# Constants as bf16 pairs on the hardware queue, a buffer of its own for the sample's transposed input, one constant operation in another form

### Which function is being tuned?

```python
def ab_layer(h, ...):                     # layer 0
    z = rms_norm(h, norm_g) @ w_in
    a_q, a_k, a_v, a_g, b_qkv, b_g, b_beta, b_alpha = split_cols(z, AB_WIDTHS)
    ...                                   # q, k by head: rms_norm
    o_a = swa_prompt(q, k, v, sinks)      # or swa_sample, with cached keys and values
    c, new_hist = causal_conv(b_qkv, conv_hist, conv_w)      # 4 taps, SiLU
    ...
    o_b, s_new = gated_delta_rule(bq, bk, bv, beta, g, s0, chunk)
    o_b = rms_norm(o_b, o_norm).reshape(Bn, T, B_WIDTH) * silu(b_g)
    return h + concatenate([o_a * silu(a_g), o_b], -1) @ w_out, ...

def gated_delta_rule(q, k, v, beta, g, s0, chunk):
    G = cumsum(g)                         # and exponentials of G, of its end and of norms
    ...

def pool_layer(h, ...):                   # layer 1: means over 2, 4, 8, 16 positions
    ...
```

### What does the change do?

The bf16 constants (cb, sbc_, kqc) are rounded to bf16 on the way into the program's inputs, two to an fp32 word, and loaded without a cast by SyncE: cb's first part right after par, and kqc, the prompt's bias and sbc_ between the cached keys (LI.5) and the convolution history (LI.4). GpSimd loads the cached values in one DMA in place of four. The transposed input of tile 0 gets the buffer xTs. One tensor_scalar in DY3 becomes a scalar_tensor_tensor with a constant tensor. The step SW is cut in parts that follow each other in the same order.

```diff
 # ORDER_POOL
-LD.5 LD.7 NA.0 LD.0 LD.12 LD.13 LD.14 LD.1 LD.2 NA.1 LD.6 LD.3 LD.8 LD.4 NA.2 ... LD.9 LD.10 ... CB.0.2.1 LD.11 KD.0.0
+LD.5 LD.7 NA.0 LD.0 LD.13 LD.1 LD.2 NA.1 LD.6 LD.3 LD.8 LD.4 NA.2 ... LD.9 LD.10 ... CB.0.2.1 KD.0.0
 # ORDER_SP
-LI.0 LI.3 LI.7 LI.1 LI.2 LI.6 LI.5 LI.4 NA.1 NA.3 NA.2 LI.8
+LI.0 LI.3 LI.9 LI.7 LI.1 LI.2 LI.6 LI.5 LI.10 LI.11 LI.12 LI.4 NA.1 NA.3 NA.2 LI.8
 # host, constants
+def _bits(a):
+    u = np.ascontiguousarray(a, np.float32).view(np.uint32)
+    h = ((u + np.uint32(0x7FFF) + ((u >> np.uint32(16)) & np.uint32(1))) >> np.uint32(16)).astype(np.uint16)
+    return h.view(np.float32)
-    return dict(cf=cf, cb=cb, sf=sf, sbc_=sb, bnd=bb, kqc=kqc.reshape(6, NKQ).astype(np.float32))
+    return dict(cf=cf, cb=_bits(cb), sf=sf, sbc_=_bits(sb), bnd=bb, kqc=_bits(kqc.reshape(6, NKQ)))
 # buffers
-cb = T("cb", [128, 768], BF16)
+cbf = T("cbf", [128, 384]); cb = cbf[:].bitcast(BF16)
+xTs = T("xTs", [128, 8, 64], BF16)
-half = T("half", [128, 11])
+half = T("half", [128, 19])
 def xT0(t):
-    return XT[unit(t) % 2][:, :, 3 + 128 * ti(t):3 + 128 * ti(t) + size(t)]
+    return XT[unit(t) % 2][:, :, 3 + 128 * ti(t):3 + 128 * ti(t) + size(t)] if t else xTs[:]
 # VectorE, NB
-if u > 1:
+if u > 2:
     on.wait_ge(pe_g, n_g(tiles(u - 2)[-1], 1))
-if u > 2:
     on.wait_ge(pool_ha, u - 2)
 # VectorE, DY3
-on.at(e.tensor_scalar(out=E[:, :, 8:12], in0=lnk[0:NT, 0:nt, :], scalar1=0.5, scalar2=-math.log(2.0), op0=ALU.mult, op1=ALU.add)).then_inc(dve_tv)
+on.at(e.scalar_tensor_tensor(out=E[:, :, 8:12], in0=lnk[0:NT, 0:nt, :], scalar=0.5, in1=half[0:NT, 11:11 + 4 * nt].rearrange("p (a h) -> p a h", a=nt), op0=ALU.mult, op1=ALU.subtract)).then_inc(dve_tv)
 # GpSimd, LD.8 (LD.11, LD.12 and LD.14 are gone)
-e.dma_start(out=SB, in_=sbc_d).then_inc(ld_sk, 16)
 e.dma_start(out=kTc, in_=ckt...).then_inc(ld_sk, 16)
-for s in range(4):
-    e.dma_start(out=vca[:, s, :, 0:64], in_=cv[:, s * 128:(s + 1) * 128]...).then_inc(ld_sk, 16)
+e.dma_start(out=vca[:, :, :, 0:64]..., in_=cv...).then_inc(ld_sk, 16)
 # GpSimd, start
+on.at(e.memset(half[:, 11:19], math.log(2.0))).then_inc(pool_set)
 # SyncE, LI
+elif k == 9:
+    e.dma_start(out=cbf[:], in_=cb_d[:, 0:384]).then_inc(ld_cb, 16)
+elif k == 10:
+    on.wait_ge(pool_set, 12)
+    for g, kT in enumerate((kTa[:].bitcast(F32), EA[:, 9522:9714]...)):
+        r = slice(64 - 64 * g, 67 - 64 * g)
+        e.dma_start(out=qTg[g][:].bitcast(F32)[r, :, :], in_=kqc_d[3 * g:3 * g + 3, 0:256]...).then_inc(ld_kc, 16)
+        e.dma_start(out=kT[r, :, :], in_=kqc_d[3 * g:3 * g + 3, 256:NKQ // 2]...).then_inc(ld_kc, 16)
+elif k == 11:
+    e.dma_start(out=EA[:, 9010:9522], in_=cb_d[:, 384:NCB // 2]).then_inc(ld_kc, 16)
+elif k == 12:
+    e.dma_start(out=Woab[:, 1672:1672 + NSB].bitcast(F32), in_=sbc_d).then_inc(ld_kc, 16)
```

More of the change, by code:

```diff
@@ L54 @@
 AV.1.0:4 PC.2.0.3:2 LR.0.2:5 PQ.4:0 LX.0.2:34 PC.2.1.0:5 AV.1.1:3 LR.0.4:1 PC.2.1.1:2 LX.0.4:16 AS.2.0.0:1 AC.0:6 LR.0.8:7 PK.4:4
-LX.0.8:33 DT.1.0:7 DW.0.0:3 AS.2.0.1:5 DT.1.1:7 AV.2.0:5 PC.2.1.2:2 PC.2.1.3:1 G.2.0:0 PC.2.2.0:5 DY2.1:7 G.1.1:6 SW:24 DV.1:1 AS.2.1.0:3
+LX.0.8:33 DT.1.0:7 DW.0.0:3 AS.2.0.1:5 DT.1.1:7 AV.2.0:5 PC.2.1.2:2 PC.2.1.3:1 G.2.0:0 PC.2.2.0:5 DY2.1:7 G.1.1:6 SW.0:24 SW.1:24 SW.2:24 SW.3:24 DV.1:1 AS.2.1.0:3
 DG.1.0:7 PC.2.2.1:3 DG.1.1:0 SK.0:6 DK.1.0:12 NB.5:7 G.2.1:4 AS.2.1.1:3 PC.2.2.2:0 PC.2.2.3:5 AT.3:1 DK.1.1:76 PQ.5:2 SK.1:3 AS.3.0.0:7
@@ L112 @@
 CB.1.2.0 CA.1.2.3 AT.1 G.0.1 NB.5 G.1.0 CB.1.2.1 NA.6 CA.2.0.0 PQ.3 CA.2.0.1 AS.1.0.0 AS.1.1.0 PK.3 AT.2 CA.2.0.2 CA.2.0.3 CB.2.0.0 LX.0.2
-NB.6 LX.0.4 CA.2.1.0 CA.2.1.1 PQ.4 CB.2.0.1 LX.0.8 PK.4 DT.1.0 AS.2.0.0 AS.2.0.1 DT.1.1 CB.2.1.0 DY1.1 CA.2.1.2 CA.2.1.3 G.2.0 SW DY3.1
+NB.6 LX.0.4 CA.2.1.0 CA.2.1.1 PQ.4 CB.2.0.1 LX.0.8 PK.4 DT.1.0 AS.2.0.0 AS.2.0.1 DT.1.1 CB.2.1.0 DY1.1 CA.2.1.2 CA.2.1.3 G.2.0 SW.0 SW.1 SW.2 SW.3 SW.4 DY3.1
 G.1.1 AS.2.1.0 CA.2.2.0 CB.2.1.1 CA.2.2.1 DG.1.0 NA.7 DG.1.1 CA.2.2.2 CA.2.2.3 AT.3 AS.2.1.1 CB.2.2.0 AS.3.0.0 AS.3.0.1 AS.3.1.0 G.2.1
@@ L152 @@
 TP.2.0.0.0 TP.2.0.0.1 TP.2.0.0.2 PK.3 AV.1.0 LR.0.2 TP.2.0.1.0 TP.2.0.1.1 TP.2.0.1.2 LR.0.4 PN.3 AV.1.1 LR.0.8 TP.2.1.0.0 TP.2.1.0.1
-TP.2.1.0.2 DT.1.0 PK.4 AC.0 DT.1.1 DY1.1 PN.4 AV.2.0 DY2.1 TP.2.1.1.0 TP.2.1.1.1 TP.2.1.1.2 SW DY3.1 G.2.0 DV.1 DG.1.0 G.1.1 TP.2.2.0.0
+TP.2.1.0.2 DT.1.0 PK.4 AC.0 DT.1.1 DY1.1 PN.4 AV.2.0 DY2.1 TP.2.1.1.0 TP.2.1.1.1 TP.2.1.1.2 SW.0 SW.1 SW.2 SW.3 SW.4 DY3.1 G.2.0 DV.1 DG.1.0 G.1.1 TP.2.2.0.0
 TP.2.2.0.1 TP.2.2.0.2 DK.1.0 DG.1.1 SK.0 NB.5 TP.2.2.1.0 DK.1.1 TP.2.2.1.1 TP.2.2.1.2 SK.1 L1.1 G.2.1 NB.6 LR.1.2 SK.2 AV.2.1 PK.5 AC.1
@@ L188 @@
 ORDER_POOL = """
[L189 to L200, removed]
+LD.5 LD.7 NA.0 LD.0 LD.13 LD.1 LD.2 NA.1 LD.6 LD.3 LD.8 LD.4 NA.2 HO.0.0 CB.0.0.0 CB.0.0.1 PK.0 CB.1.0.0 HA.2 MZ HO.0.1 PK.1 CB.1.0.1 CB.0.1.0 NA.3 CB.0.1.1 PK.2 CB.1.1.0 LD.9 LD.10 HO.0.2 CB.1.1.1 CB.0.2.0 NA.4 DY3.0 CB.0.2.1 KD.0.0 DK.0.0 CB.1.2.0 NA.5 L1.0 CB.1.2.1 NA.6 PK.3 CB.2.0.0 HA.3 CB.2.0.1 PK.4 CB.2.1.0 SW.0 SW.1 SW.2 SW.3 SK.0 DY3.1 CB.2.1.1 KD.1.0 NA.7 SK.1 DK.1.0 DK.1.1 SK.2 CB.2.2.0 L1.1 SK.3 PK.5 CB.2.2.1 NA.8 KD.1.1 CB.3.0.0 CB.3.0.1 ON.0.0 PK.6 CB.3.1.0 HA.4 SA.1.0 CB.3.1.1 DY3.2 WO SA.1.1 CB.3.2.0 DK.2.0 DK.2.1 L1.2 CB.3.2.1 PK.7 NA.9 HA.5 CB.4.0.0 KD.2.0 CB.4.0.1 SA.2.0 CB.4.1.0 PK.8 NA.10 CB.4.1.1 CB.4.2.0 ON.1.0 KD.2.1 ON.1.1 CB.4.2.1 CB.5.0.0 CB.5.0.1 PK.9 NA.11 DY3.3 NA.12 KD.3.0 HA.6 DK.3.0 DK.3.1 L1.3 SA.2.1 CB.5.1.0 CB.5.1.1 NA.13 CB.5.2.0 NA.14 PK.10 CB.5.2.1 KD.3.1 CB.6.0.0 CB.6.0.1 PK.11 CB.6.1.0 WL.8 CB.6.1.1 DY3.4 KD.4.0 CB.6.2.0 HA.7 PK.12 NA.15 CB.6.2.1 DK.4.0 DK.4.1 L1.4 PK.13 CB.7.0.0 ON.2.0 CB.7.0.1 NA.16 CB.7.1.0 HA.8 KD.4.1 CB.7.1.1 ON.2.1 PK.14 CB.7.2.0 CB.7.2.1 WL.0 SA.3.0 CB.8.0.0 PK.15 WL.3 CB.8.0.1 PK.16 CB.8.1.0 SA.3.1 WL.1 CB.8.1.1 WL.2 ON.3.0 ON.3.1 CB.8.2.0 SA.4.0 E1.0 DY3.5 DK.5.0 DK.5.1 E1.1 WL.7 L1.5 SA.4.1 E1.2 ON.4.0 WL.6 WL.4 CB.8.2.1 KD.5.0 KD.5.1 SA.5.0 ON.4.1 DY3.6 E1.3 DK.6.0 DK.6.1 L1.6 SA.5.1 E1.4 ON.5.0 KD.6.0 KD.6.1 ON.5.1 E1.5 SA.6.0 E1.6 DY3.7 DK.7.0 DK.7.1 L1.7 ON.6.0 SA.6.1 KD.7.0 E1.7 ON.6.1 E1.8 KD.7.1 DY3.8 E1.9 SA.7.0 DK.8.0 SA.7.1 DK.8.1 E1.10 L1.8 ON.7.0 KD.8.0 KD.8.1 ON.7.1 E1.11 E1.12 SA.8.0 SA.8.1 ON.8.0 E1.13 ON.8.1 E1.14 E1.15 E1.16 WL.5
@@ L201 @@
 """
 ORDER_SP = """
[L203 to L210, removed]
@@ L211 @@
-O.16.1 EO.12.1 EO.13.1 SB.8.1 EU.15.1 EU.16.1 EO.14.1 EO.15.1 EO.16.1
+LI.0 LI.3 LI.9 LI.7 LI.1 LI.2 LI.6 LI.5 LI.10 LI.11 LI.12 LI.4 NA.1 NA.3 NA.2 LI.8 NA.4 MX NA.5 SW.2 SW.3 SW.4 SW.5 NA.6 CB.2.1.3 HO.0.2 PK.0 CB.2.0.3 AC.0 RI.2.1 SK.0 SK.1 SK.2 AC.1 AC.2 SK.3 CB.2.2.3 GI.1 NA.7 RI.2.0 RI.2.2 CI.0 NA.8 CB.3.0.3 CB.3.1.3 CB.3.2.3 RI.3.1 CB.4.0.3 GI.0 RI.3.0 AC.4 SO RI.3.2 AC.3 NA.9 CB.4.1.3 CB.4.2.3 AC.5 NA.10 AC.6 GI.3 CB.5.0.3 NA.11 RI.4.1 RI.4.0 NA.12 AC.7 RI.4.2 AC.8 CB.5.1.3 CB.5.2.3 CB.6.0.3 NA.14 NA.13 CB.6.1.3 RI.5.1 AC.9 GI.2 CB.6.2.3 RI.5.0 RI.5.2 CB.7.0.3 CI.2 AC.10 CI.1 AC.11 O.0.0 CB.7.1.3 AC.12 CB.7.2.3 O.0.1 O.1.0 CI.3 GI.4 GI.5 O.1.1 E1.0 O.2.0 CI.4 CB.8.1.3 CB.8.0.3 PK.16 AC.13 O.2.1 CI.5 GI.6 O.3.0 E1.1 O.3.1 E1.2 AC.14 CI.6 RI.6.1 CB.8.2.3 CI.7 GI.7 RI.6.0 O.4.0 GI.8 RI.6.2 O.4.1 O.5.0 O.5.1 EO.0.1 O.6.0 O.7.0 RI.7.1 CI.8 RI.7.0 O.6.1 EO.1.1 GI.9 O.7.1 O.8.0 EO.2.1 O.8.1 CI.10 CI.9 AC.15 GI.10 RI.7.2 AC.16 EO.3.1 O.9.1 O.9.0 RI.8.1 CI.11 RI.8.0 GI.11 CI.12 GI.12 EO.4.1 EO.5.1 RI.8.2 O.10.0 UH.8 GI.14 O.10.1 O.11.0 GI.13 EO.6.1 O.11.1 O.12.0 O.12.1 EO.7.1 EO.8.1 CI.13 CI.15 CI.14 O.13.0 O.13.1 GI.15 GI.16 EO.9.1 CI.16 O.14.1 O.14.0 EO.10.1 O.15.0 O.15.1 EO.11.1 O.16.0 O.16.1 EO.12.1 EO.13.1 SB.8.1 EU.15.1 EU.16.1 EO.14.1 EO.15.1 EO.16.1
@@ L344, in build_program @@
     wic = din("wic", [128, 8 * 2048]); wgrp = din("wgrp", [128, 8 * 256]); woc = din("woc", [128, 8 * 1024])
-    par_d = din("par", [128, NPAR]); cf_d = din("cf", [128, NCF]); cb_d = din("cb", [128, NCB])
-    sf_d = din("sf", [128, NSF]); sbc_d = din("sbc_", [128, NSB]); bnd_d = din("bnd", [128, NBB]); kqc_d = din("kqc", [6, NKQ])
+    par_d = din("par", [128, NPAR]); cf_d = din("cf", [128, NCF]); cb_d = din("cb", [128, NCB // 2])
+    sf_d = din("sf", [128, NSF]); sbc_d = din("sbc_", [128, NSB // 2]); bnd_d = din("bnd", [128, NBB]); kqc_d = din("kqc", [6, NKQ // 2])
     yp = dout("yp", [SEQ, D]); ys = dout("ys", [64, D])
@@ L442, in build_program @@
         WM = Wab[:, 20480:20480 + 2048].rearrange("p (g c n) -> p g c n", g=4, c=2)
-        cf = T("cf", [128, NCF]); cb = T("cb", [128, 768], BF16); par = T("par", [128, NPAR])
+        cf = T("cf", [128, NCF]); cbf = T("cbf", [128, 384]); cb = cbf[:].bitcast(BF16); par = T("par", [128, NPAR])
         def CF(name, n):
@@ L502, in build_program @@
         tv = T("tv", [128, 2, 4]); e4 = T("e4", [128, 2, 2, 4]); EE = T("EE", [128, 2, 2, 16]); gtS = T("gtS", [128, 16])
-        half = T("half", [128, 11]); rec = T("rec", [128, 2, 4]); fo = T("fo", [128, 2, 4])
+        half = T("half", [128, 19]); rec = T("rec", [128, 2, 4]); fo = T("fo", [128, 2, 4])
         SFa = Woab[:, 0:1672].bitcast(F32); SB = Woab[:, 1672:1672 + NSB]
@@ L581, in build_program @@
```

(85 more changed lines are left out.)

8 lines of the change are left out of this document (5 added, 3 removed).

### What did one profiled run look like?

How to read it: one execution, slowest core, us unless ns; L and a number is a source line. 1 busy time by engine, 2 the same in 40 slices (tenths; PEclk the granted TensorE clock), 3 DMA queues, 4 the chain that set the end, 5 groups by cost and what they waited for, 6 DMA issues and landing times.

```text
span 727.9 us, 20807 instructions; the slowest of 8 cores (721.6 to 727.9 us)
## 1 busy us (share of the span) xinstructions
PE 650.4 (89%) x8276; PEld 482.1 (66%) x8363; DVE 541.0 (74%) x1260; ACT 479.6 (66%) x946; POOL 343.5 (47%) x405
## 2 busy tenths in 40 slices
PE   0677886989899999899999999999999999999986
...
DVE  0386787999999999999996956865786776566444
...
GB/s 177 191 120 151 125 1 88 118 143 59 130 125 145 38 118 76 116 67 59 167 161 204 191 232 116 94 184 111 117 117 112 178 92 68 145 124 116 89 61 74
DMA packets 37975, 87.32 MB, mean 120 GB/s; under 512 B 7395, under 2 KB 12783, under 8 KB 36214
## 3 DMA queue, kind: packets, MB, share of 16 engines
...
## 4 chain that ended last, share of the span: by engine, by line
PE 60%; DVE 10%; ACT 9%; POOL 7%; DMA 7%; issue 6%; POOLq 0%; DVEq 0%; ACTq 0%; SPq 0%
PE psb L657 16%; PE psb L652 11%; PE psb L682 8%; PE psb L1021 6%; DMA t_Wab<-wab 3%; DVE t_EA L1406 3%; DMA t_EA<-hd 2%; DMA yp<-t_EA 2%; PE psb L1086 2%; PE psb L885 2%; PE psb L1064 1%; PE psb L870 1%; PE psb L890 1%; ACT t_EA L1205 1%; PE psb L818 1%
## 5 line engine op out<-in xcount | busy, mean ns | idle before, releaser
L1406 DVE SCALAR_TENSOR_TENSOR t_EA<-psb,t_par,t_EA 128x256 f32<-128x256 f32 x288 | 119.8, 474 | 8.1 <-ACT t_EA L1157 7.6
L682 PE MATMUL psb<-t_EA,t_Wab 128*128 128x259 bf16 x768 | 103.2, 283 | 4.5 <-ACT t_EA L1205 1.3
L1758 POOL TENSOR_TENSOR t_thp<-t_thp,t_EA 128x512 f32<-128x512 f32 (+1 forms) x54 | 63.8, 1182 | 64.2 <-ACT t_thp L1164 52.3
L682 PEld LDWEIGHTS psb<-t_EA,t_Wab 128*128 128x128 bf16 x768 | 73.1, 101 | 20.9 <-ACT t_EA L1205 2.4
L657 PE MATMUL psb<-t_Wab,t_EA 128*128 128x512 bf16 (+3 forms) x389 | 80.9, 350 | 3.4 <-DVE t_EA L1389 0.8
L652 PE MATMUL psb<-t_xb,t_Wab 128*128 128x128 bf16 (+1 forms) x1088 | 64.5, 218 | 3.4 <-DVE t_DT L1668 2.5
L652 PE MATMUL psb<-t_EA,t_Wab 128*128 128x128 bf16 (+1 forms) x1088 | 65.0, 217 | 2.4 <-DVE t_qnb L1422 0.9
L652 PEld LDWEIGHTS psb<-t_xb,t_Wab 128*128 128x128 bf16 x1088 | 60.3, 98 | 6.5 <-issue 3.2
L652 PEld LDWEIGHTS psb<-t_EA,t_Wab 128*128 128x128 bf16 x1088 | 61.1, 97 | 4.1 <-DVE t_qnb L1422 1.2
L657 PE MATMUL psb<-t_Wab,t_xb 128*128 128x512 bf16 (+1 forms) x250 | 59.6, 379 | 1.4 <-issue 0.3
L657 PEld LDWEIGHTS psb<-t_Wab,t_EA 128*128 128x128 bf16 (+1 forms) x408 | 38.5, 100 | 31.8 <-issue 1.9
...
## 6 DMA issues: line engine op xcount, KB each, us to landing
...
```

The lines of the kernel that those rows point to most:

```text
L682: i = on.at(e.matmul(bank[b][:, 0:259], lhsT=WC(c)[:, j, k, :], rhs=XT[u % 2][:, k, :], start=(k == 0), stop=(k == 7)))
L1406: on.at(e.scalar_tensor_tensor(out=yv[k % 4], in0=bank[bk][:, r:r + 256], scalar=w, in1=yv[k % 4], op0=ALU.mult, op1=ALU.add)).then_inc(dv ...
L1758: on.at(e.tensor_tensor(out=pair_of(thp[:], W), in0=pair_of(thp[:], W), in1=pair_of(yv2(k), W), op=ALU.mult)).then_inc(pool_silu)
```

### How long did it take before?

| | before |
|---|---|
| median of 3 runs | 729.7 us |
| the profiled execution, its time | 729.44 us |
| its span, slowest core (core 4); all cores | 727.9 us; 721.6 to 727.9 us |
| TensorE matmuls busy | 650.4 us (89%) |
| VectorE busy | 541.0 us (74%) |
| ScalarE busy | 479.6 us (66%) |
| GpSimd busy | 343.5 us (47%) |
| DMA bytes, first 60 us: software queue / hardware queue | 5.93 MB / 4.08 MB |
| loads in their SBUF size: cb / sbc_ / ck / sf / sconv | 192 / 704 / 256 / 418 / 72 KB |

### What was predicted before the run?

The prediction took the start as bound by loads, then VectorE up to about 380 us, later TensorE. Head -1, constant operation -5.2, late history +3 gave about -3 us: 726.5 us, range 720.5 to 733.5.

### What happened to the run time?

Slower: a run takes 1.6% more time than it did.

The changed kernel takes 742.0 us (median of 4 runs, 741.45 to 742.07) against 729.9 us (median of 4 runs; the three runs of the table before gave 729.7 us): the ratio is 1.016, with a 95% interval of 1.0142 to 1.0178. It is slower by 12 us. The profiled execution took 741.45 us; its slowest core spans 739.9 us, the others 736.6 us or more.

A forecast was written before the change was run, and what follows sets the result against it.

The forecast's parts named there:

- the price of the late history: Kernel start: history queued behind about 1,150 KB of constants lands near 37 to 40 us; 2.5 to 5 us reach the end.
- the gain from the operation: DY3 on VectorE: a three-operand form takes about 0.2 us instead of 1.03, once 2.61; together 5.2 us saved.
- the bad case: Kernel start: the convolution history lands at 42 us or later and the taps start 7 us late; 733 us.
- the slack: Before the first taps, said to start at 34.70 us: 5 us of the history's delay cost nothing.
- The head: Kernel start: early identity lets TensorE's first transposes run near 9 us, last weight block moves perhaps 2 us; gain 1 us.
- The sample's own transposed input: Transposed input of the sample gets its own buffer: removes a wait that shows no idle time; gain nothing.
- The other side: History at 42 us or later, taps 7 us late, carried through VectorE's full stretch, operation returns 3 us: 733 us; slower 0.31.

### Why was the prediction wrong?

The prediction was 726.5 us, a gain of 3 us: 1 us from the start of the kernel, 5.2 us from one small VectorE operation in another form, less 3 us for a convolution history that lands later. Measured is a loss of 12 us. Two terms failed: the price of the late history, about 12 us and not 3, and the gain from the operation, nothing and not 5.2 us.

**The main cause.** The bf16 constants went from the software to the hardware queue, and there they were issued ahead of the convolution history, 72 KB that the first taps of VectorE need. The history landed at 42.87 us in place of 29.24, the taps began at 41.8 to 43.2 us in place of 30.4 to 33.0 on the eight cores, 10.0 to 11.4 us late, and the delay was never made up: 11.4 us at 121 us, 12.3 us at 578 us, 12.0 us at the end of core 4. That this alone is enough was shown with the old kernel and only its history issued late: taps at 41.7 to 44.5 us, time up by 1.68%. With the history, and then also the input of tile 3, put ahead of the constants in the changed kernel, the loss fell from 1.6% to 0.87% and 0.36%.

**The price of the late history (+3 us) is the larger of the two steps that failed.** Its mechanism was right, its size was off fourfold, by two readings. First, the landing: the prediction put it at 37 to 40 us, with 42 as the bad case, and it was 42.87. Its sum was also worked out wrong: 1,150 KB at 2.3 MB in 27 us are 13.5 us and not 11, and 29.24 plus 13.5 is 42.7 us. That this agrees with the measured time is in part luck, as the mean pace does not set the landing. The history moves as 128 packets of 576 bytes. On core 4 of the changed kernel half of them had started by 27.9 us (23.2 us before the change) and 120 by 38.3, but the last eight only started at 41.8 to 42.4 us (28.7 us for the last before the change), and the load has landed when the last is there. Second, the slack: it was measured to the piece of taps at 34.70 us, because that piece is in the chain of waits. The chain shows only the pieces that it passes through; VectorE's first taps on that core began at 32.98 us, and at 30.4 to 32.8 us on the others. So there were about 4 us of slack and not 5 (29.24 to 32.98 us).

**A second load stood behind the same constants, and the prediction has no term for it.** The input of tile 3, issued near 24 us on that queue, took 20.68 us when only the history had been put ahead, and ScalarE waited 5.39 us for it. In the changed kernel that wait lies within the longer one. The Trainium skill, page "DMA: Bandwidth & Descriptors", section "Queues, rings and completion order", says that each DMA engine takes turns between the queues that have work and consumes one queue's descriptors in ring order. By that rule bytes put on a queue delay what is issued behind them, while the other queue keeps its turns. The traces agree: history and tile 3 came late, and the four blocks of the first convolution weights were there by 30.14 us, though from 20 to 30 us the software queue moved 0.81 MB where it had moved 1.13, and the hardware queue 1.81 MB where it had moved 0.98.

**The constant operation (-5.2 us) gave nothing, and this is the second step that failed.** The prediction took the 1.03 us for 128x8 values, and the 2.61 us in one place, as the cost of the tensor_scalar form, and 0.2 us as that of a three-operand form. The new form takes 1024 ns in the median and 2602 ns once, where the old one took 1028 and 2608. The time is a wait within the instruction, as its end shows. Timeline of the changed kernel, three places:

```profile
78.31 1.27 POOL L1746 TENSOR_TENSOR t_thp<-t_thp,t_EA 128x512 f32<-128x512 f32 x1 [1.74 <-ACT t_thp L1152]
...
78.56 1.04 DVE L1529 SCALAR_TENSOR_TENSOR t_EE<-t_lnk,t_half 64x4 f32<-64x4 f32 x1
...
131.86 1.58 POOL L1849 TENSOR_SCALAR t_hx<-t_kdec,t_Woab 64x512 bf16<-64x512 bf16 x1 [1.70 <-PE psb L969]
...
132.86 2.60 DVE L1529 SCALAR_TENSOR_TENSOR t_EE<-t_lnk,t_half 128x8 f32<-128x8 f32 x1
133.41 2.02 POOL L1789 TENSOR_TENSOR t_DT<-t_cf,t_tv 128x512 f32<-128x512 f32 x2
...
191.45 2.03 POOL L1789 TENSOR_TENSOR t_DT<-t_cf,t_tv 128x512 f32<-128x512 f32 x2 [1.50 <-DVE t_tv L1526]
191.49 1.02 DVE L1529 SCALAR_TENSOR_TENSOR t_EE<-t_lnk,t_half 128x8 f32<-128x8 f32 x1
```

VectorE's 64x4 operation ends at 79.60 us, GpSimd's at 79.58; the long one at 135.46, GpSimd's second at 135.43; the third lasts as long as one of GpSimd's two of 1.01 us. The operation just before it in DY3, of the same 128x8 size but with an input in PSUM, takes 0.17 us. The Trainium skill, page "SBUF — State Buffer", section "Who interferes with whom", says that VectorE shares an SBUF port pair with GpSimd, that a tensor_scalar can take it in a fast mode, and that an instruction with two SBUF inputs contends with a GpSimd instruction that reads SBUF; the later one waits until the first has finished. By that rule the change replaced one contending form by another, and the equal times agree. The form alone does not cost it. The kernel before already had a three-operand operation of that size with both inputs in SBUF:

```profile
L1507 DVE SCALAR_TENSOR_TENSOR t_lnb<-t_sp,t_lnk x9: 147/160/1243, 63.8 to 575.6; 128x8 f32<-128x8 f32 x8, 64x4 f32<-64x4 f32 x1
```

Eight of the nine take 0.15 to 0.16 us, five of them with GpSimd idle. One of the eight lies in the midst of a GpSimd operation of 1.99 us on 10 values a partition (L1772), so not every GpSimd operation holds it up. The ninth, of 1.24 us, ends at 301.46 us, and a GpSimd operation of 1.29 us beside it ends at 301.44. The tensor_scalar right behind it (L1508, 128x8) takes 0.15 to 0.17 us in all nine places. So 0.2 us was right for the form and wrong for the place: in seven of the eight places with 128x8 values GpSimd's work on t_DT, released by VectorE's own t_tv operation (in brackets at 191.45 us), starts 0.04 us before the operation in question. No run moved the operation away from that work, so what moving it would give back is not shown.

**The head (-1 us)** was put too well. The identity brought the first transposes from 21.15 to 15.71 us and not to 9, as it took 13.3 us to land even as the third load. In front of the inputs and keys it cost: tile 1's input came at 21.94 in place of 17.57 us, the keys at 28.73 in place of 26.05. That an earlier start of those transposes would hardly reach the end was right. A part of the 2.6 us that were left with both loads put ahead may lie here: in that run the four cores whose taps began by 33.3 us span 722.7 to 726.4 us and the four with later taps 726.7 to 733.2 us, and on the hardware queue only the identity's 192 KB had been added ahead of keys and history. No run took the identity away.

**The sample's own transposed input (0 us)** removed a wait that had no idle time; nothing in the traces speaks against it, and no run took it alone. **The other side.** The prediction named a loss as the strongest rival, 733 us, with the history at 42 us or later and the taps 7 us late. That is the right mechanism; the taps were 10 to 11.4 us late, and there was no gain from the operation, put at 3 us there, against them.
